# The order of attention and projections from a search over 40 kept courses, and block-diagonal sample queries

**Trace summary.** One profiled execution on the slowest core, in us unless ns is written; L12 is line 12 of the kernel. 1 busy time (PEld: TensorE's weight loads), 2 busy tenths in 40 slices (PEclk: granted clock), 3 DMA queues, 4 the chain that ended last, 5 costly groups with the idle time before them and its releaser, 6 DMA issues.

```text
span 708.2 us, 16479 instructions; the slowest of 8 cores (701.1 to 708.2 us)
## 1 busy us (share of the span) xinstructions
PE 654.2 (92%) x5110; PEld 368.7 (52%) x5110; DVE 331.4 (47%) x945; ACT 366.9 (52%) x726; POOL 223.1 (32%) x588
## 2 busy tenths in 40 slices
PE   3879999869998998899899988999999999999997
PEld 1344555346565655556555555654444545666643
DVE  2585877414454454545545675564222233322244
ACT  3375666456777766768667776762222201233200
POOL 2064445601433414234322254344322201222210
PEclk9999999998999999999999999999999999999999
DMA  8957997693748647535650425244950089400024
GB/s 167 163 144 200 216 229 177 139 141 58 109 54 86 85 65 90 67 69 65 89 79 16 88 40 74 50 72 100 166 105 0 1 264 263 143 1 1 1 105 148
DMA packets 85335, 73.15 MB, mean 103 GB/s; under 512 B 63297, under 2 KB 65473, under 8 KB 84610
## 3 DMA queue, kind: packets, MB, share of 16 engines
q0 software_dynamic: 23568, 25.33, 26.9%
q1 hardware_dynamic: 61682, 46.77, 26.4%
HBM read 68.77 MB, written 17.83 MB: 122 GB/s over the span
## 4 chain that ended last, share of the span: by engine, by line
PE 72%; ACT 7%; issue 7%; DVE 6%; DMA 4%; POOL 3%; SPq 0%; DVEq 0%; POOLq 0%; ACTq 0%
PE psall L788 13%; PE psall L816 8%; PE psall L1011 8%; PE psall L1035 8%; PE psall L1017 8%; PE psall L1047 8%; PE psall L918 7%; PE psall L878 4%; ACT TMP L1154 3%; PE psall L947 2%; DMA TMP<-TMP 2%; PE psall L860 1%; DMA v_p<-TMP 1%; DVE TMP L1480 1%; PE psall L804 1%
## 5 line engine op out<-in xcount | busy, mean ns | idle before, releaser
L1154 ACT ACTIVATE TMP<-psall,consts 128x768 bf16<-128x768 f32 (+2 forms) x204 | 159.4, 829 | 43.3 <-PE psall L878 24.9
L1542 DVE SCALAR_TENSOR_TENSOR TMP<-TMP,psall 128x512 f32<-128x512 f32 (+2 forms) x80 | 47.3, 594 | 111.3 <-PE psall L1035 58.1
L816 PE MATMUL psall<-WA,XNT 128*128 128x512 bf16 (+1 forms) x432 | 94.0, 385 | 5.2 <-DVE XNT L1286 4.4
L788 PE MATMUL psall<-WB,XNT 128*128 128x512 bf16 (+1 forms) x432 | 96.0, 374 | 0.4 <-DVE TMP L1379 0.3
L1766 POOL TENSOR_TENSOR KVQ<-TMP 128x512 bf16<-128x512 f32 (+2 forms) x40 | 43.5, 1090 | 141.8 <-DVE TMP L1542 141.8
L918 PE MATMUL psall<-KVQ,TMP 128*128 128x129 bf16 x1088 | 82.4, 222 | 6.2 <-DVE TMP L1480 4.7
L1220 ACT ACTIVATE TMP<-psall,consts 128x512 f32<-128x512 f32 (+2 forms) x40 | 24.5, 613 | 116.5 <-PE psall L1011 86.9
L918 PEld LDWEIGHTS psall<-KVQ,TMP 128*128 128x128 bf16 x1088 | 64.9, 99 | 24.7 <-issue 23.3
L816 PEld LDWEIGHTS psall<-WA,XNT 128*128 128x128 bf16 (+1 forms) x432 | 40.1, 104 | 49.6 <-issue 10.3
L878 PE MATMUL psall<-KVQ 64*128 64x384 bf16 (+2 forms) x408 | 53.6, 312 | 8.4 <-ACT TMP L1154 6.7
L788 PEld LDWEIGHTS psall<-WB,XNT 128*128 128x128 bf16 (+1 forms) x432 | 38.6, 101 | 37.4 <-issue 4.2
(11 more groups left out here) (157 smaller groups left out, 990.4 us busy)
## 6 DMA issues: line engine op xcount, KB each, us to landing
OAB<-x_p SPq DMA_DIRECT2D x15, 512.0 KB, 9.2
y_p<-KVQ SPq DMA_DIRECT2D x24, 256.0 KB, 2.7
WB<-w_in POOLq DMA_DIRECT2D x20, 256.0 KB, 8.0
KVQ<-x_p SPq DMA_DIRECT2D x9, 512.0 KB, 5.4
k_p<-TMP SPq DMA_DIRECT2D x16, 256.0 KB, 3.6
v_p<-TMP SPq DMA_DIRECT2D x16, 256.0 KB, 6.4
WA<-ck POOLq DMA_DIRECT2D x8, 512.0 KB, 6.3
WA<-cv POOLq DMA_DIRECT2D x8, 512.0 KB, 8.1
```

Of the source, the lines that this page charges most:

```text
L788: ins = e.matmul(dst, lhsT=XNT[:, kc_, c0:c0 + nt], rhs=Wt[:, kc_, cols], start=(kc_ == 0), stop=(kc_ == 7))
L816: ins = e.matmul(dst, lhsT=XNT[:, c, c0:c0 + nt], rhs=Wt[:, c, cols], start=(c == 0), stop=(c == 7))
L1154: ins = e.activation(out=p[:, 0:768].rearrange("p (c n) -> p c n", c=2)[:, :, c0:nq], in_=two[:, :, c0:nq], func=AF.Exp, bias=btab[:, col: ...
L1542: e.scalar_tensor_tensor(out=u[i][:, 0:n], in0=th[i][:, 0:n], scalar=1.0, in1=banks[4 * half + 2 + m][:, 0:n], op0=ALU.add, op1=ALU.mult). ...
```

**Starting point.**

| | before |
|---|---|
| median of 3 runs (lowest, highest) | 708.91 us (708.82, 709.29) |
| profiled execution | 709.78 us |
| span of its slowest core | 708.2 us |
| TensorE (PE) busy | 654.2 us, 92% |
| ScalarE (ACT) busy | 366.9 us, 52% |
| VectorE (DVE) busy | 331.4 us, 47% |
| GpSimd (POOL) busy | 223.1 us, 32% |

**Reference program.**

```python
h = rmsnorm(x, norm_g) @ w_in                      # 1024 -> 6144 columns
qa, ka, va, za, qb, kb, vb, zb, ga, gb = split(h)  # qa, ka normed per half-head of 64
# branch A, 4 heads: two softmaxes each, block-causal, ALiBi
s = einsum('bqhcd,bkhcd->bhcqk', qa, k_all) * 64**-0.5 - slopes * dist
s = where(allowed, s, -inf); p = softmax(s)
oa = einsum('bhqk,bkhe->bqhe', p[:, :, 0] - lam * p[:, :, 1], v_all)
# branch B, 4 heads: retention in chunks
ob = (qb @ kb.T * d_intra) @ vb + xi * (qb @ r);  r = decay * r + (kb * zeta).T @ vb
oa = rmsnorm(oa, subln_g) * (1 - lam_init) * silu(za);  ob = rmsnorm(ob) * silu(zb)
y = x + (sigmoid(ga) * (oa @ w_oa) + sigmoid(gb) * (ob @ w_ob)) @ w_out
```

**Patch.** The order of the middle is now found by a search. A `Course` is a partial order with clocks of its own (`Clocks`), whose durations are constants in the text of the kernel. For each group of two attention steps, every kept course is continued with each allowed number of fills (up to three, in three places), and the 40 continuations with the least modelled TensorE time that is neither fill nor values are kept. The course whose modelled TensorE clock ends first gives the order. The clocks know a fixed extra time of TensorE when it goes from products on 64 rows to products on 128 rows or back.

The queries of the sample are stored block-diagonally: for each head, half 0 in rows 0 to 63 of one block of columns, half 1 in rows 64 to 127 of the other, and zeros elsewhere. One product of 128 rows and 128 columns then gives both halves of a head, in one bank in place of two. The diagonal's mask table `Ttab` moves to memory that the middle reuses, and is loaded after the last v projection.

```diff
-HOP_US = 0.1
-TURN_US = 0.2
-AHEAD_US = 8.0
-ROOT_US = 3.8
-LATER_US = 1.0
-TURN_DMA_US = 1.5
-TURN_LANDS_US = 2.5
+LATER_US = 0.6
+AHEAD_US = 9.0
+FIRST_TURN_US = 9.0
+KEPT = 40
+FILLS = [(a, b, c) for a in range(4) for b in range(2) for c in range(3) if a + b + c <= 3]
...
+class Clocks:
+    SEM = 0.2
+    ON_PE = {"act": 0.25, "dve": 0.24}
+    PE_US = {"za": 1.73, "rk": 1.73, "rv": 1.73, "rz": 1.73, "rq": 0.875, "rs": 0.224, "ru": 0.224, "ro": 0.455, "sf": 0.0}
+    HALF_US = {"rq": 0.25, "za": 1.06, "rk": 1.06, "rv": 1.06, "rz": 1.06}
+    EXP_US = {3: 0.782, 2: 0.569, 1: 0.36, 4: 1.0}
+    ROOT_US = 3.45
...
+    def pe(self, us, by_rows, *inputs):
+        t = max((self.now["pe"],) + inputs)
+        if by_rows != self.by_rows:
+            t += 0.095
+            self.by_rows = by_rows
+        self.now["pe"] = t + us
+        return t + us + 0.1
...
+    def scores(self, *group):
+        done = []
+        for (u, j), pair, _ in group:
+            if u[0] == "p":
+                done.append(self.pe(0.054 * self.blocks(u, j), True, self.at("pair", pair)))
+            else:
+                done.append(self.pe(0.225 if u[1] < 8 else 0.4, False, self.at("pair", pair), self.at("kcT", u[1], j // 2)))
+        for i, ((u, j), pair, _) in enumerate(group):
+            if u[0] == "p" and j >= TILES[u[1]][0]:
+                done[i] = self.pe(0.115, False)
+        for i, ((u, j), pair, _) in enumerate(group):
+            back = self.at("pv", *self.exps[-3]) if len(self.exps) >= 3 else 0.0
+            t = self.on("act", self.EXP_US[self.blocks(u, j)], done[i], back) + self.ON_PE["act"]
+            self.made["exp", u, j] = self.made["pair", pair] = t
+            self.made["scored", u, j] = done[i]
+            self.exps = self.exps[-2:] + ((u, j),)
...
+    def values(self, step, pt, last):
+        u, j = step
+        us = 0.23 if u[0] == "s" else 0.115 * self.blocks(u, j)
+        inputs = [self.at("exp", u, j), self.at("vc", u)]
+        if j == Plan.unit_steps(u)[0]:
+            inputs.append(self.at("sums"))
+        self.made["pv", u, j] = t = self.pe(us, False, *inputs)
+        self.useful += us
+        if last and u[0] == "s" and u[1] < 7:
+            self.made["vc", ("s", u[1] + 1)] = self.on("pool", 1.28, t) + 6.0
...
+    def rk(self, b, bk):
+        t = self.pe(self.fill_us(("rk", b)), False, self.at("bank", bk))
+        t = self.on("dve", 0.6, t, self.at("ru_mm", b - 1))
+        self.made["bank", bk] = t + self.ON_PE["dve"]
+        self.made["kbT", b] = self.turn(2.6 if b else FIRST_TURN_US, t + 0.3, self.at("rs_mm", b - 1))
+        if b == 0:
+            self.on("pool", 0.63)
...
+class Course:
...
+    def waste(self):
+        return self.clocks.now["pe"] - self.filled - self.clocks.useful
...
+    def settle(self):
+        while self.later:
+            item = min(self.later, key=self.ready)
+            if self.ready(item) + LATER_US > max(self.clocks.now["pe"], self.clocks.now["dve"]):
+                return
+            self.emit(item)
...
+    def put_next(self, base, gate_first, share):
+
+        self.settle()
+        if self.floats and self.clocks.at("sums") + 4.0 < self.clocks.now["pe"]:
+            f = self.floats[0]
+            self.floats = self.floats[1:]
+            self.put(f)
+        if self.gates and (gate_first or self.gates[0][0] <= share or self.base >= len(base)):
+            self.put_gates([self.gates[0][1]])
+        elif self.base < len(base):
+            self.base += 1
+            self.put(base[self.base - 1])
+        else:
+            return False
+        return True
...
-        def put_next(limit):
-
-            settle()
-            share = stepped / whole
-            gate = [("za", gates[0][1])] if gates else []
-            urgent = gate if gate and gates[0][0] <= share + 0.04 else []
...
-        def fill(inputs):
-            while True:
-                idle = max(inputs()) - self.clock["pe"]
-                due = whole_fill * stepped / whole
-                if filled < due:
-                    if not put_next(max(idle, 0.2)):
-                        break
-                elif idle < 0.25 or filled > due + AHEAD_US or not put_next(0.5):
-                    break
...
+        groups = [seq[n:n + 2] for n in range(0, len(seq), 2)]
...
+        kept = [first]
+        for k, group in enumerate(groups):
+            tried = []
+            for course in kept:
+                for before, between, inside in FILLS:
+                    for gate_first in (False, True):
+                        if gate_first and (before + between + inside == 0 or not course.gates
+                                           or course.gates[0][0] > course.stepped / whole + 0.25):
+                            continue
+                        new = course.copy()
+                        if self.pass_group(new, groups, k, base, (before, between, inside), gate_first, whole, score):
+                            ahead = new.filled - whole_fill * new.stepped / whole
+                            if k <= 3 or k == len(groups) - 1 or -4.0 <= ahead <= AHEAD_US:
+                                tried.append(new)
+            tried.sort(key=Course.waste)
+            kept, like = [], {}
+            for course in tried:
+                key = (course.base, len(course.gates))
+                like[key] = like.get(key, 0) + 1
+                if like[key] <= 3 and len(kept) < KEPT:
+                    kept.append(course)
...
+        best = min(kept, key=lambda course: course.clocks.now["pe"])
+        self.steps += best.steps()
...
+    def pass_group(self, course, groups, k, base, fills, gate_first, whole, score):
+
+        before, between, inside = fills
+        group = groups[k]
+        share = course.stepped / whole
+        for ahead, what in ((3, "turn_keys"), (0, "load_keys")):
+            for u, j in groups[k + ahead] if k + ahead < len(groups) else ():
+                if u[0] == "s" and u[1] < 8 and j == 0:
+                    course.step(what, u[1])
+        for u, j in group:
+            if u[0] == "p" and j == self.unit_steps(u)[-1]:
+                course.put_gates(TILES[u[1]])
+        for n in range(before):
+            if not course.put_next(base, gate_first and n == 0, share):
                 return False
+        course.settle()
+        if k + 1 < len(groups):
+            score(course, k + 1)
+        for n in range(between):
+            if not course.put_next(base, gate_first and before == 0, share):
                 return False
+        for i, (u, j) in enumerate(group):
+            if i:
+                for n in range(inside):
+                    if not course.put_next(base, gate_first and before + between + n == 0, share):
+                        return False
+                course.settle()
+            course.stepped += self.step_cost(u, j)
+            last = j == self.unit_steps(u)[-1]
+            course.step("values", (u, j), (2 * k + i) % 3, last)
+            if last:
+                if u[0] == "p":
+                    course.settle_a()
+                    course.order_a += (u,)
+                course.step("finish", u)
+                if u[0] == "p":
+                    course.later += (("squares", u),)
+                elif u[1] == 8:
+                    course.floats += (("sf", 0),)
+        return True
 
...
-    Ttab = sb("Ttab", [128, 4, 128], BF)
...
-    qT_s = sb("qT_s", [128, 4, NS], BF)
+    qT_s = sb("qT_s", [128, 4, 2, NS], BF)
...
+    Ttab = ar.take(512).rearrange("p (h c) -> p h c", h=4)
...
+        def own_q(h):
+
+            return qT_s[:, h, :, :].rearrange("p c q -> p (c q)")
+
         def scores_of(step, pair):
             u, j = step
             two = [banks[2 * pair], banks[2 * pair + 1]]
-            for c in range(2):
+            for c in range(2 if u[0] == "p" else 1):
                 take(2 * pair + c, "exp", u, j)
             if u[0] == "p":
                 h = u[2]
...
                 need("kcT", u[1], j // 2)
                 need("qT", 0)
                 for h in range(4):
-                    for c in range(2):
-                        ins = e.matmul(two[c][:, h * 64:h * 64 + 64], lhsT=kcT[j // 2][64 * c:64 * c + 64, j % 2, h, :],
-                                       rhs=qT_s[64 * c:64 * c + 64, h, :], start=(h == 0), stop=(h == 3),
-                                       skip_group_check=True)
+                    ins = e.matmul(two[0][:, h * 128:(h + 1) * 128], lhsT=kcT[j // 2][:, j % 2, h, :], rhs=own_q(h),
+                                   start=(h == 0), stop=(h == 3), skip_group_check=True)
             else:
                 need("kT", 0)
                 for h in range(4):
-                    for c in range(2):
-                        ins = e.matmul(two[c][0:NS, h * 64:h * 64 + 64], lhsT=kT_s[64 * c:64 * c + 64, h, :],
-                                       rhs=qT_s[64 * c:64 * c + 64, h, :], start=(h == 0), stop=False,
```

(297 more changed lines are left out.)

43 lines of the change are left out of this document (5 added, 38 removed).

**Outcome.** Change in run time: -1.4%.

The kernel with the change took 700.38 us (median of four runs, 696.74 to 702.60), the kernel before beside it 709.10 us. The ratio is 0.9862, 95% interval 0.9838 to 0.9887: faster by 1.4%. The profiled execution took 696.74 us, span 695.2 us on core 4 (before: 708.2 us on core 6); TensorE is busy 649.3 us in it, 93%. A time in this document is the median of all runs of a kernel, while its ratio leaves out the few runs in which the cores of a die worked at a granted clock of 0.82 to 0.96: two of ten of the old order with the new storage (711.32 us without them), one of ten of the old rule with 9.0 us (706.62) and one of four of the search with one kept course (729.22).

The account below looks back on a forecast made before the run. TensorE's queue was taken as the bound, busy 323.2 of 350 us. Gains of 5 + 5 + 1 + 2 less 3.2 made about 9.8 us, of which 8 were taken off the time: 701 us, range 694 to 709.

Parts of the forecast that it names:

- its main cause, that TensorE waits less: Between about 150 and 500 us, the reordering can only win what TensorE waits for, 26.8 us idle of 350.
- its allowance: Part of the 9.8 us sum expected to return as new waits where the clocks are off, leaving 8 us.
- nearly all of the first turned key's 5 us would be filled: Before the first retention scores: largest single wait, 5.0 us, nearly all filled because the new clocks hold a longer first turn.
- half of the waits on exponentials and sums would be filled: Waits on ScalarE's exponentials (5.9 us) and VectorE's sums (4.7 us): about half of 10.6 us filled, 5 us more.
- small waits together: Small waits at other lines may give 1 us.
- The sample's new scores: Four whole-array products near 0.39 us replace eight half-array ones in 0.29 us; 32 steps at 0.10 us add 3.2 us.
- changes of row mode: Between sample steps and ordinary products: some 20 changes at 0.095 us fall away, put at about 2 us in all.
- The way to the other side: Modelled latencies too short for transposes and roots; ten new 1 us waits and dearer sample scores give 713 us; slower 0.12.

**Why the prediction was right, and which steps of it were not.**

**The cause.** The searched order made the kernel faster: with it alone, and the sample's storage as before, it took 699.55 us against 700.38 with the whole change and 709.10 before. It works because TensorE waits less in the middle, the stretch of attention and fills in which TensorE is the busiest engine. Over the six cores whose traces have all products, in the mean, its idle time there fell from 25.7 to 16.1 us, and 3.2 us that half clock had cost were gone, while its work grew by 1.0 us. In the median core the middle became 11.5 us shorter, 316.1 in place of 327.6 us.

**Two things in the search are needed.** The first is that its clocks know how late the first turned key comes, the block of keys that a DMA turns for the first scores of retention. The rule before, told of it by one constant, took 706.65 us; the search, told 2.6 us in place of 9.0, took 711.61 us. The second is breadth: the same search with one kept course in place of 40 took 729.54 us. Its own clocks had ended the middle at 323.3 us, and at 304.9 with 40 courses, 18.4 us apart. The chip's difference was larger (345.1 against 316.1 us): idle time grew by the same 18.4 us, and half clock, which the clocks do not know, cost 8.9 us besides. So the clocks ranked these two orders rightly, and understated what the bad one costs.

**The time, 701 us forecast, came out right (700.38), and so did its main cause, that TensorE waits less; the terms did not all, and that the time came so close is in part luck.** The median core's middle gained 11.5 us, more than the forecast's 9.8 before its allowance and 8 after it. The slowest core sets the time, and it fell further behind the others, which the forecast did not reckon with: over the runs it lay 3.0 us behind the median core with the kernel before and 5.6 with the change.

- The step that nearly all of the first turned key's 5 us would be filled held for that wait (1.2 us left). But idle time in the opening, the first 26 us of the middle, fell only from 5.4 to 3.4 us, since the filled stretch has small waits of its own. Another 1.9 us of the opening's gain came from the granted clock, which the sum left out.
- That clock stood in the trace before. These are the windows of the wait and of the products behind it, core 6 of the kernel before, the granted clock third from the end:

```profile
152.00:158.00 6.00, 1.13 (x16) 0.68 (x12) 0.00 (x0) 2.45 (x4) 0.00 (x0) 0.88 1.55 137
160.90:164.00 3.10, 3.10 (x12) 1.08 (x12) 0.00 (x0) 0.60 (x1) 0.00 (x0) 0.61 0.74 164
```

  From 157 to 163 us the granted clock was 0.50, from the end of the 5.0 us wait on into the work behind it, where this cost some 2.6 us on this core. There eight products of 512 columns took 3.10 us, mostly at half clock (1.2 of its 2.4 GHz); the kernel after does eight such products in 1.89 us in its opening, at full clock. These are the two timeline lines, before:

```profile
160.89 3.10 PE L788 MATMUL psall<-WB,XNT 128*128 128x512 bf16 x8
```

and after:

```profile
160.67 1.89 PE L926 MATMUL psall<-WB,XNT 128*128 128x512 bf16 x8
```

  The Trainium skill describes this in "TensorE: Matmul & The Clock Gate", section "HAM oscillation — how this bites in real kernels": a wait on a transfer lets TensorE's clock fall to half, and the work behind the wait starts cold. By that rule, the trace agrees, with 3.10 against 1.89 us.
- The step that half of the waits on exponentials and sums would be filled failed for exponentials: the waits of scores on them went up, from 6.7 us in the whole trace before to 8.7. The waits on sums fell by more than was forecast: on VectorE's sums, at prompt and sample together, from 7.3 us (4.7 and 2.6) to 1.1 for the prompt, with none of note left at the sample. Before, on exponentials and on the sample's sums:

```profile
PE psall L878 <- ACT TMP L1154: 6.7, 19, 0.5
PE psall L926 <- DVE TMP L1480: 2.6, 4, 1.1
```

  Behind the opening idle time fell by 8.0 us in all (20.6 to 12.6, over the six cores whose traces have all products), where 6 had been forecast for these and for small waits together. So the packing gave more than was forecast for it, and by other waits than were named.
- The sample's new scores were forecast to cost 3.2 us, with 2 us given back by fewer changes between products on 64 and on 128 rows (changes of row mode), 1.2 net. TensorE's work rose by 0.9 us with the new storage in the old order (298.9 to 299.8) and by 1.0 in the new (299.0 to 300.0). The net was right; that 2 us come from row modes was only argued, and no run here separates it. In measured time the new storage in the old order took 712.53 us, 0.56% (0.28 to 0.85) longer; in the searched order it took nothing that can be told apart (ratios 0.9862 and 0.9893 with it, 0.9883 without).
- On row modes the Trainium skill says in "TensorEngine Tiling (Array Packing)", section "Key Properties", that changing the tiling mode drains TensorE. No run here shows how long that takes.
- The way to the other side, a tightly packed order that stalls where a modelled latency is too short, at 713 us, is real, though by one latency and not by many small misses: with 2.6 us for the first turn the change took 711.61 us, in part by cores that came late out of the first stage.

**What to carry to other kernels.**

Before an order is searched, the few latencies that are far from the usual one have to be in the model: one wrong constant (2.6 in place of 9.0 us) turned a gain of 8.7 us into a loss of 2.8, and left the median core's middle 2.2 of the 11.5 us that it had gained. Then look ahead with many courses; each group's locally cheapest continuation gave an order 4% slower than the whole change's. When a long wait of TensorE is priced from a trace, the slow products behind it are to be added to the wait, here some 2.6 us behind a wait of 5.0.

**What had not been expected.**

The transfer that turns the first key takes 9.7 to 11.8 us on the eight cores of the kernel before, where the clocks of the search hold 2.6 us for the later ones. The cached keys and values are loaded just then, and the DMA share of that opening is 1.07 in core 0's window of the kernel before; that this load is the cause was argued, not tried. The chain of waits of the kernel before, core 6, has it as one piece (start, us):

```profile
146.18 11.80 DMA TMP<-TMP
```

So the 9.0 us of the new clocks are still short, and the kernel after waits up to 1.2 us there.

The median core's middle gained 11.5 us, the timed kernel 8.7. The slowest core sets the time, and it is often one that came late out of the first stage, which the order does not touch. The source view of the prompt's scores, with the change run once more, on core 4 and then on core 5:

```profile
L1020 PE MATMUL psall<-KVQ x408: 212/323/333, 149.3 to 464.6; 64*128 64x384 bf16 x107, 64*128 64x128 bf16 x16, 64*128 64x256 bf16 x13
...
L1020 PE MATMUL psall<-KVQ x408: 213/323/333, 141.5 to 457.3; 64*128 64x384 bf16 x107, 64*128 64x128 bf16 x16, 64*128 64x256 bf16 x13
```

Both middles last nearly the same (315.3 and 315.8 us), but core 4 starts 7.8 us later. In the waits from 60 to 100 us of the two cores, ScalarE waits for the stores of v to free its buffer:

```profile
ACT TMP L1247 <- DMA v_p<-TMP: 9.4, 3, 5.9
...
ACT TMP L1247 <- DMA v_p<-TMP: 1.1, 1, 1.1
```

From 60 to 100 us core 4's granted clock is 0.91, core 5's 1.00. Three cores were late in this execution, four in the one of the search told 2.6 us for the first turn, none in that of the kernel before (141.1 to 144.6 us). The spans of the runs behind the ratios say more. In the 34 runs with the mask table in its old place (the kernel before, and the old rule told of the slow turn) the slowest core lies 3.2 us behind the median core on average, and over 5 us in one run. In the 29 runs with the table moved it lies 5.3 us behind, and over 5 us in 15. The searched order with the old storage of the queries has it too (5.3 us), and the old order with the new storage in part (4.2 us). So neither the wider queries nor the searched order is needed for it. Whether the moved load of the table is the cause was not tried alone and stays open.
